# Zero rows that widen mLSTM's small matmuls and local attention's keys to 128 rows, and half of the output weights in attention's tiles

**Profiler page.** One profiled execution on the slowest core, in us unless ns is written; L12 is line 12 of the kernel. 1 busy time (PEld: TensorE's weight loads), 2 busy tenths in 40 slices (PEclk: granted clock), 3 DMA queues, 4 the chain that ended last, 5 costly groups with the idle time before them and its releaser, 6 DMA issues.

```text
span 1778.3 us, 24859 instructions; the slowest of 8 cores (1764.7 to 1778.3 us)
## 1 busy us (share of the span) xinstructions
PE 1625.9 (91%) x8940; PEld 770.2 (43%) x8940; DVE 628.5 (35%) x953; ACT 599.4 (34%) x945; POOL 275.3 (15%) x389
## 2 busy tenths in 40 slices
PE   3699999988889989999999999998788998999997
...
PEclk9899999966996799999999999997699669999999
...
GB/s 181 178 158 160 128 112 84 73 41 51 115 10 48 35 163 76 130 108 91 74 97 147 158 140 90 57 88 40 38 113 27 48 24 158 56 95 72 52 78 95
DMA packets 44654, 164.08 MB, mean 92 GB/s; under 512 B 5486, under 2 KB 14807, under 8 KB 34936
## 3 DMA queue, kind: packets, MB, share of 16 engines
...
HBM read 296.94 MB, written 9.45 MB: 172 GB/s over the span
## 4 chain that ended last, share of the span: by engine, by line
PE 79%; ACT 6%; issue 5%; DMA 4%; DVE 3%; SPq 1%; POOL 1%; ACTq 0%; DVEq 0%; POOLq 0%
PE pp L724 17%; PE pp L706 16%; PE pp L708 16%; PE pp L826 4%; PE pp L1870 4%; PE pp L2071 3%; PE pp L1849 2%; PE pp L2149 2%; DMA sb_xT<-xT 2%; PE pp L820 2%; DMA sb_slot<-wo 2%; PE pp L1852 2%; PE pp L1888 1%; ACT sb_arena L1931 1%; PE pp L1846 1%
## 5 line engine op out<-in xcount | busy, mean ns | idle before, releaser
L706 PE MATMUL pp<-sb_hT,sb_slot 128*128 128x512 bf16 x1408 | 336.6, 382 | 13.9 <-ACT sb_hT L628 13.9
L708 PE MATMUL pp<-sb_hT,sb_slot 128*128 128x512 bf16 x1408 | 333.9, 380 | 0.0
L724 PE MATMUL pp<-sb_arena,sb_slot 128*128 128x512 bf16 x1408 | 306.5, 379 | 4.8 <-DVE sb_arena L759 4.8
L759 DVE TENSOR_TENSOR sb_arena<-sb_arena,pp 128x512 bf16<-128x512 f32 x176 | 120.7, 687 | 504.5 <-ACT sb_arena L745 504.5
L745 ACT ACTIVATE sb_arena<-pp 128x512 f32<-128x512 f32 x176 | 104.6, 596 | 482.3 <-PE pp L708 482.2
L706 PEld LDWEIGHTS pp<-sb_hT,sb_slot 128*128 128x128 bf16 x1408 | 135.9, 98 | 177.6 <-issue 22.3
L708 PEld LDWEIGHTS pp<-sb_hT,sb_slot 128*128 128x128 bf16 x1408 | 138.1, 98 | 167.5 <-issue 2.5
L724 PEld LDWEIGHTS pp<-sb_arena,sb_slot 128*128 128x128 bf16 x1408 | 136.7, 98 | 168.7 <-issue 5.5
L608 ACT ACTIVATE sb_sqb<-sb_xT 128x512 bf16<-128x512 f32 x112 | 64.9, 622 | 315.1 <-DVE sb_xT L682 298.5
L682 DVE SCALAR_TENSOR_TENSOR sb_xT<-pp,sb_Gcoef,sb_xT 128x512 f32<-128x512 f32 x96 | 71.3, 750 | 265.7 <-PE pp L724 233.1
L1870 PE MATMUL pp<-sb_arena 128*128 128x512 bf16 (+3 forms) x272 | 91.3, 433 | 35.5 <-ACT sb_arena L1931 26.9
...
## 6 DMA issues: line engine op xcount, KB each, us to landing
sb_slot<-gu POOLq DMA_DIRECT2D x44, 1024.0 KB, 10.2
...
sb_slot<-dftF POOLq DMA_DIRECT2D x8, 1024.0 KB, 14.9
sb_slot<-dftG POOLq DMA_DIRECT2D x8, 1024.0 KB, 9.5
...
sb_slot<-win POOLq DMA_DIRECT2D x4, 1024.0 KB, 8.9
sb_slot<-wo POOLq DMA_DIRECT2D x4, 1024.0 KB, 15.7
```

The lines of the kernel that those rows point to most:

```text
L706: pe.matmul(pg[:], lhsT=s3[:, k, jj * 128:(jj + 1) * 128], rhs=g.hT[:, k, CH(c)], start=k == 0, stop=k == 7)
L708: i_ = pe.matmul(pu[:], lhsT=s3[:, k, 256 + jj * 128:256 + (jj + 1) * 128], rhs=g.hT[:, k, CH(c)], start=k == 0, stop=k == 7)
L724: i_ = pe.matmul(g.ps[(o + 2) % 6][:], lhsT=s3[:, j, :], rhs=g.aT[:, j, CH(c)], start=j == 0, stop=j == NFF - 1)
L759: dve.tensor_tensor(out=g.aT[:, 2 * i + jj, CH(c)], in0=g.sg[:, u % 3, :], in1=g.ps[2 * (u % 3) + 1][:], op=ALU.mult).then_inc(s["ff_a"])
```

**Old kernel.**

- median of 3 runs: 1781.42 us (1780.57, 1781.42, 2018.79)
- profiled execution: 1779.34 us, span of core 5 1778.3 us
- spans of the cores: 1764.7 us (core 3) to 1778.3 us (core 5)
- PE busy: 1625.9 us, 91% of the span
- DVE, ACT, POOL busy: 628.5, 599.4, 275.3 us
- mean granted clock: 0.916 to 0.923 by core

**Reference program.**

```
x = x + 0.5 * gate2 * swiglu(rmsnorm(x) * (1 + scale1) + shift0)          # FFN1
h = rmsnorm(x) * (1 + scale4) + shift3
u = h @ w_in                                                             # one input projection
y = concat(mlstm_bidir(4 heads of 64), global attention(4 heads, 2 kv heads),
           local attention(window +-128, 4 heads, 2 kv heads, sinks), hyena(FFT convolution, 256 channels))
x = x + gate5 * (y @ w_out)
x = x + 0.5 * gate8 * swiglu(rmsnorm(x) * (1 + scale7) + shift6)          # FFN2
```

**Patch.**

**Zero rows in mLSTM.** The keys `ak` [128, 2, T] become `akp` [128, 4, T]: each head has a tile with its keys in its own 64 rows and zeros in the other 64. The score matmul takes all 128 rows of it, against all rows of the queries' tile, which hold two heads. `pcT` gets 64 zero rows and `selc` 128 rows, so L1252, L1255, L915 and L918 multiply 128 rows. POOL writes the zeros (five memsets, 64 x 1024 each, in each layer), DVE copies the keys in 64-row pieces.

**Zero rows in local attention.** `ks` becomes `ks0` and `ks1`, one for each key head, each with 64 zero rows; L1849's matmul takes 128 rows. ACT copies keys in two pieces, POOL writes two memsets of 64 x 1280, a load of context keys is split in two.

**wo0 out of the slots.** `wo0` leaves PLAN and gets its own tile over attention's output buffers and probabilities. POOL issues its load when attention's last product is done, ahead of hyena's spectra. Each later load in the slots moves one place ahead. The modulation loads of FFN2, whose tile `wo0` overlaps, wait for the 12th output of the output product instead of the first.

A filter semaphore is replaced by DVE's own counter, and `qw` moves to another address. The core of the diff:

```diff
--- before.py
+++ after.py
...
@@ -55,7 +55,7 @@
 PLAN = (["gu0_%d" % i for i in range(11)] + ["dn0_%d" % i for i in range(8)]
-        + ["A1", "A2", "AG", "AS", "D1", "D2", "F0", "F1", "F2", "F3", "G0", "G1", "G2", "G3", "wo0", "wo1"]
+        + ["A1", "A2", "AG", "AS", "D1", "D2", "F0", "F1", "F2", "F3", "G0", "G1", "G2", "G3", "wo1"]
...
@@ -265,12 +265,11 @@
     m.aqT, o = carve(g, o, [128, 2, T], BF16)
-    m.ak, o = carve(g, o, [128, 2, T], BF16)
+    m.akp, o = carve(g, o, [128, 4, T], BF16)
...
     m.kwp, o = carve(g, o, [128, 2, 4, 192], BF16)
-    m.qw, o = carve(g, o, [128, 2, 2, T], BF16)
...
@@ -309,7 +308,7 @@
     a.qs, o = carve(g, o, [128, 2, T], BF16)
-    a.ks, o = carve(g, o, [128, 1280], BF16)
+    a.ks0, o = carve(g, o, [128, 1280], BF16)
...
@@ -320,6 +319,9 @@
     a.PT, _ = carve(g, r2, [128, 3, 1024], BF16)
+
+    a.ks1, _ = carve(g, 12 * 1024, [128, 1280], BF16)
+    g.wo0, _ = carve(g, r2, [128, 4096], BF16)
...
@@ -778,7 +780,7 @@
     if n:
-        g.nc.gpsimd.wait_ge(s["rs_ps"], (3 * l + 1) * 16 + 1)
+        g.nc.gpsimd.wait_ge(s["rs_ps"], (3 * l + 1) * 16 + WO_AT[3, 1] + 1)
...
@@ -901,6 +903,7 @@
         pe.wait_ge(s["ml_pct"], l + 1)
+        pe.wait_ge(s["zeros"], 7 * l + 5)
...
@@ -910,12 +913,12 @@
     pb = g.ps[u % 2 if u < 4 else 7]
-    sel = g.k["selc"][0:24, 16 + (2 * dr + j) * 128:144 + (2 * dr + j) * 128]
+    sel = g.k["selc"][:, 16 + (2 * dr + j) * 128:144 + (2 * dr + j) * 128]
     if dr == 0:
-        x = pe.matmul(pb, lhsT=sel, rhs=m.pcT[0:24, CH(c)], start=True, stop=True)
+        x = pe.matmul(pb, lhsT=sel, rhs=m.pcT[:, CH(c)], start=True, stop=True)
...
         for t in range(4):
-            x = pe.matmul(pb[:, TK(t)], lhsT=sel, rhs=m.pcT[0:24, TK(7 - 4 * c - t)], start=True, stop=True)
+            x = pe.matmul(pb[:, TK(t)], lhsT=sel, rhs=m.pcT[:, TK(7 - 4 * c - t)], start=True, stop=True)
...
@@ -1015,7 +1018,7 @@
     act.wait_ge(s["ml_pt"], l + 1)
-    act.activation(out=m.pcT, in_=g.ps[6].bitcast(BF16)[0:64, :], func=AF.Copy).then_inc(s["ml_pct"])
+    act.activation(out=m.pcT[0:64, :], in_=g.ps[6].bitcast(BF16)[0:64, :], func=AF.Copy).then_inc(s["ml_pct"])
...
@@ -1030,7 +1033,8 @@
         dve.wait_ge(s["ml_pf"], 8 * l + 4 * c + ti + 1)
-        dve.tensor_copy(out=m.ak[:, ti - 2, CH(c)], in_=g.ps[ti % 2][:]).then_inc(s["ml_ak"])
+        dve.tensor_copy(out=m.akp[0:64, 2 * (ti - 2), CH(c)], in_=g.ps[ti % 2][0:64, :])
+        dve.tensor_copy(out=m.akp[64:128, 2 * (ti - 2) + 1, CH(c)], in_=g.ps[ti % 2][64:128, :]).then_inc(s["ml_ak"])
...
@@ -1157,6 +1161,13 @@
     pool.memset(m.parts, 0.0).then_inc(s["ml_mem"])
+    pool.wait_ge(s["ml_mem"], 3 * l + 3)
+    pool.memset(m.pcT[64:128, :], 0.0).then_inc(s["zeros"])
+    for h in range(4):
+        rows = slice(64, 128) if h % 2 == 0 else slice(0, 64)
+        pool.wait_ge(s["zeros"], 7 * l + h + 1)
+        pool.memset(m.akp[rows, h, :], 0.0).then_inc(s["zeros"])
+    pool.wait_ge(s["zeros"], 7 * l + 5)
...
@@ -1249,10 +1260,10 @@
                   rhs=k["maskb"][:].unsqueeze(2).to_broadcast([128, 2, 2, 128]), start=True, stop=False)
-        pe.matmul(v4(pb), lhsT=m.pcT[:, TK(i)], rhs=k["selc"][0:64, 8 + y:16:2].unsqueeze(2).to_broadcast([64, 4, 128]),
+        pe.matmul(v4(pb), lhsT=m.pcT[:, TK(i)], rhs=k["selc"][:, 8 + y:16:2].unsqueeze(2).to_broadcast([128, 4, 128]),
...
         for n in range(4):
-            x = pe.matmul(pb[:, TK(n)], lhsT=k["selc"][0:64, 2 * n + y:2 * n + y + 1].to_broadcast([64, 128]), rhs=m.pcT[:, TK(i)],
+            x = pe.matmul(pb[:, TK(n)], lhsT=k["selc"][:, 2 * n + y:2 * n + y + 1].to_broadcast([128, 128]), rhs=m.pcT[:, TK(i)],
...
@@ -1269,10 +1280,8 @@
         for y in range(2):
-            rows = slice(64 * y, 64 * y + 64)
-            x = pe.matmul(g.ps[2 + y][:, TK(n)], lhsT=m.ak[rows, n % 2, TK(t)], rhs=m.aqT[rows, n % 2, TK(t)], start=True, stop=True)
-            if n == 3:
-                x.then_inc(s["ml_sp"])
+            x = pe.matmul(g.ps[2 + y][:, TK(n)], lhsT=m.akp[:, 2 * (n % 2) + y, TK(t)], rhs=m.aqT[:, n % 2, TK(t)], start=True, stop=True)
+    x.then_inc(s["ml_sp"])
...
@@ -1609,7 +1618,8 @@
     else:
-        act.activation(out=a.ks[:, cols], in_=ko, func=AF.Copy).then_inc(s["p_kc"])
+        act.activation(out=a.ks0[0:64, cols], in_=ko[0:64, :], func=AF.Copy).then_inc(s["p_kc"])
+        act.activation(out=a.ks1[64:128, cols], in_=ko[64:128, :], func=AF.Copy).then_inc(s["p_kc"])
...
@@ -1747,14 +1757,20 @@
         if n == 7:
-            pool.dma_start(out=a.ks[:, 0:256], in_=d["skT"][l]).then_inc(s["ld_at"], 16)
+            pool.dma_start(out=a.ks0[0:64, 0:256], in_=d["skT"][l, 0:64]).then_inc(s["ld_at"], 16)
+            pool.dma_start(out=a.ks1[64:128, 0:256], in_=d["skT"][l, 64:128]).then_inc(s["ld_at"], 16)
+    pool.wait_ge(s["p_tp"], 6 * l + 6)
+    pool.memset(a.ks0[64:128, :], 0.0).then_inc(s["zeros"])
+    pool.wait_ge(s["zeros"], 7 * l + 6)
+    pool.memset(a.ks1[0:64, :], 0.0).then_inc(s["zeros"])
+    pool.wait_ge(s["zeros"], 7 * l + 7)
...
-LD_AT = 16 * 11
+LD_AT = 16 * 12
...
@@ -1829,13 +1845,14 @@
     if x == 0:
-        pe.wait_ge(s["p_kc"], 6 * l + 6)
+        pe.wait_ge(s["p_kc"], 8 * l + 8)
...
         pe.wait_ge(s["p_fs"], 6 * l + 6)
+        pe.wait_ge(s["zeros"], 7 * l + 7)
...
@@ -1845,8 +1862,7 @@
         else:
-            rows = slice(64 * (h // 2), 64 * (h // 2) + 64)
-            k = pe.matmul(o, lhsT=a.ks[rows, TK(mt)], rhs=a.qs[rows, h % 2, qs], start=True, stop=mt < 2)
+            k = pe.matmul(o, lhsT=(a.ks1 if h // 2 else a.ks0)[:, TK(mt)], rhs=a.qs[:, h % 2, qs], start=True, stop=mt < 2)
...
@@ -2120,6 +2136,10 @@
     pool, s, h = g.nc.gpsimd, g.s, g.h
+
+    pool.wait_ge(s["m_pv"], NX * (l + 1))
+    pool.wait_ge(s["st_v1"], 64 * (l + 1))
+    pool.dma_start(out=g.wo0, in_=g.w["wo"][l, 0]).then_inc(s["ld_wo"], 16)
...
@@ -2129,7 +2149,7 @@
         pool.tensor_tensor(out=h.Y[:, ft, 1, :], in0=PQ[:, 0, :], in1=PQ[:, 1, :], op=ALU.add).then_inc(s["h_y1"])
-    for nm in ("G3", "wo0", "wo1", "gu2_0", "gu2_1"):
+    for nm in ("G3", "wo1", "gu2_0", "gu2_1", "gu2_2"):
...
@@ -2139,9 +2159,12 @@
     for o, (dt, c) in enumerate(WO_ORDER):
-        nm = "wo%d" % (dt // 4)
-        s3 = slot3(g, l, nm)
-        pe.wait_ge(*landed(g, l, nm))
+        if dt < 4:
+            s3 = g.wo0.rearrange("p (k n) -> p k n", k=8)
+            pe.wait_ge(s["ld_wo"], 16 * (l + 1))
+        else:
+            s3 = slot3(g, l, "wo1")
+            pe.wait_ge(*landed(g, l, "wo1"))
...
```

More of the change, by code:

```diff
@@ L186, in tensors @@
     for nm, shp in (("lp", [128, NL, LPW]), ("cflags", [128, 4]), ("ident", [128, 128]), ("blockones", [128, 128]),
-                    ("tri", [128, 3, 128]), ("maskb", [128, 256]), ("selc", [64, 528]), ("ropeP", [128, 128]), ("ropeCS", [128, 2, T]), ("swamask", [128, 8, 384]),
+                    ("tri", [128, 3, 128]), ("maskb", [128, 256]), ("selc", [128, 528]), ("ropeP", [128, 128]), ("ropeCS", [128, 2, T]), ("swamask", [128, 8, 384]),
                     ("gmQ", [64, T]), ("gmK", [64, 1280]), ("fw1", [33, 128]), ("fw2", [128, 128]), ("fw3", [128, NL, 256]),
@@ L289, in arena_views @@
     m.wkm, o = carve(g, o, [128, 8, 8])
+    m.qw, o = carve(g, o, [128, 2, 2, T], BF16)
     assert o <= 72 * 1024
@@ L345 @@
 SEMS = ("ld_x0 ld_x1 ld_c ld_b ld_k ld_kb k_pool k_dve k_sc ld_w0 ld_w1 ld_w2 ld_w3 ld_ms0 ld_ms1 ld_ms2 ld_ms3 ld_ms4 ld_ms5 ld_ms6 ld_ms7 mod_mm mod_a mod_g "
-        "fl_d ld_f ld_fw ld_wn fl_b fl_pe fl_a fl_w fl_zh nm_sq nm_mm nm_ln nm_rs nm_mul nm_h ff_gu ff_sg ff_a rs_ps rs_x v_own "
-        "st_o ml_mem ml_pf ml_aq ml_ak ml_gp ml_gt ml_lf ml_cum ml_x ml_pc ml_pt ml_pct ml_wkl ml_wk ml_dec ml_dc ml_wb ml_we ml_qw0 ml_qw1 "
+        "fl_d ld_f ld_fw ld_wn fl_pe fl_a fl_w fl_zh nm_sq nm_mm nm_ln nm_rs nm_mul nm_h ff_gu ff_sg ff_a rs_ps rs_x v_own "
+        "st_o ml_mem zeros ml_pf ml_aq ml_ak ml_gp ml_gt ml_lf ml_cum ml_x ml_pc ml_pt ml_pct ml_wkl ml_wk ml_dec ml_dc ml_wb ml_we ml_qw0 ml_qw1 "
         "ml_st ml_av ml_mf ml_em ml_es ml_sc ml_scl ml_tk ml_kt ml_sg ml_go ml_va ml_e0 ld_C0 "
@@ L350 @@
         "k_rope ld_cs ld_at ld_sm a_es p_f p_ra p_sq p_ss p_ln p_rs p_rp p_tb p_tg p_u p_tp p_fg p_fs p_kc p_v p_vo p_va p_one "
-        "st_k0 st_k1 st_v0 st_v1 m_qk m_ex m_pv m_rd m_ln m_rs m_nd h_pf h_raw h_id h_st h_zf h_zb h_tp h_zt h_zh "
+        "st_k0 st_k1 st_v0 st_v1 m_qk m_ex m_pv m_rd m_ln m_rs m_nd ld_wo h_pf h_raw h_id h_st h_zf h_zb h_tp h_zt h_zh "
         "hy_f h_zc h_pa h_y0 h_pq h_y1 hy_g h_yb h_ym "
@@ L430, in pool_start @@
     pool.dma_start(out=k["maskb"].rearrange("p a b -> p (a b)"), in_=g.d["maskb"]).then_inc(s["ld_kb"], 16)
-    pool.dma_start(out=k["selc"][0:64, :], in_=g.d["selc"]).then_inc(s["ld_kb"], 16)
+    pool.dma_start(out=k["selc"][:], in_=g.d["selc"]).then_inc(s["ld_kb"], 16)
 def pe_filter(g, t):
@@ L481, in dve_filter @@
     y = f.rr[:, t % 2, :]
-    dve.tensor_tensor(out=y, in0=g.ps[2 + t % 4], in1=f.fb3.rearrange("p a b -> p (a b)"), op=ALU.add).then_inc(s["fl_b"])
```

(11 more changed lines are left out.)

1 line of the change is left out of this document (removed).

**After the run.** The edit saved 3.5% of the run time.

The changed kernel took 1719.96 us (median of 4, 1716.94 to 1923.2) against 1782.62 (median of 4), a ratio of 0.9647 with an interval of 0.9624 to 0.967: 63 us faster. Forecast were 1711 us and a range of 1698 to 1736.

The account below looks back on a forecast made before the run. PE, busy for 91% of the span, was taken as the bound, its clock as the question. Gains 21.2 + 2.0 + 6.7 + 4.5 = 34.4 us a layer, 68.8 in two: 1779.3 - 68.8 = 1711 us, range 1698 to 1736.

Parts of the forecast that it names:

- The mechanism: In local attention and mLSTM's loop, matmul shape sets PE's clock; 128 rows, zeros included, bring 2.4 GHz.
- Local attention: Local stage: from 55.7 to 34.5 us at full clock, a gain of 21.2 us a layer.
- 6.3 + 0.7: PE's waiting in local attention: 6.3 us over 24 steps, plus 0.7 for the last global head's reciprocal.
- the 0.26 of global attention: Waiting per step in local attention, 0.26 us, taken from global attention's 10.6 us in about 40 steps.
- Hyena's first products: First F products after local attention: 4.0 us at 0.50 become 2.0, a gain of 2.0 a layer.
- a clock that falls at the hand-over: Bound for hyena's first F products: no gain if the clock falls between local attention and hyena.
- mLSTM's loop: First to eighth mask product, 41.3 us before: gain 9.4 - 1.3 - 1.4 = 6.7 us a layer.
- The pairs: mLSTM's scores lose their pairing of two 64-row heads: 0.2 us a chunk at full clock, 1.4 in seven chunks.
- The first interval: mLSTM's first chunk runs at the low clock after PE's 4.54 us idle time: 1.3 us lost.
- Memsets and copies: Added zero writes on POOL and key copies on DVE: cost nothing; uncovered copies would be 2.8 us a layer.
- Output weights: Output product after hyena: starts 2.8 us earlier, its first part 1.7 faster; gain 4.5 us a layer.
- Rival A: wo0's transfer holds up its queue; the wait returns at G or wo1: 1720 us, chance 0.08.

Follow-up runs that it names:

- the fillers: Changed kernel plus matmuls nobody reads where PE idles: only ahead of hyena's first products 1719.51 us, at all the tried places 1709.09 us.
- pairs run: Changed kernel with only mLSTM's score matmuls put back to pairs of 64 rows, with one key tile and its copies: 1719.47 us, ratio 0.9668.
- the repeat: The changed kernel measured once more, nothing altered, as base for the kernels with filler matmuls: ratio 0.9654 against the kernel before.
- filler N: Changed kernel plus fourteen unread matmuls in each feed-forward stage but the first, where PE waits for normalized tokens: 1714.02 us, ratio 0.9628.
- the output weights alone: Kernel before with only wo0's earlier load and what follows from it in the queue; all matmuls as before: 1773.68 us, ratio 0.9984.

**Why the prediction was right, and where not.**

The mechanism held: rows of zeros raised TensorE's clock in both stages, to 1.00 and 0.92, each by its own rows. The rule of the Trainium skill that I had weighed ("TensorE: Matmul & The Clock Gate", Part 1, What's actually happening), that the clock goes by how busy the engine has been, would have left local attention as it was; it was busy for 99% at 0.51 and is busy for 72% at 1.00. Where PE idles ahead of a stretch, the rule of the Trainium skill and the trace agree: with the fillers, which kept it busy, hyena's first products went from 0.60 to 1.00.

- *Local attention*, forecast 21.2 a layer: 19.2 and 19.4. The stage is 36.2 us, not 34.5. The step that was mis-sized is the wait: PE idles 36.2 - 25.9 = 10.3 us, where I had 6.3 + 0.7. Of this 1.6 is the wait for the last global head (DVE's L2011, behind the reciprocal) in place of 0.7, and the other 8.7 us in 24 steps are 0.36 a step, not the 0.26 of global attention. PE's own 25.9 us in place of 27.5 hid a part of it. ACT is busy for 30.48 of 36.2, 84%, where I had said about 90%. The step costs 3.8 us in two layers.
- *Hyena's first products*, forecast 2.0 a layer: none on core 5 (48.1 to 48.4, 48.5 to 48.3). This step failed. I had named the case, a clock that falls at the hand-over, as a bound, but taken the other: the last unit's chain of exponentials and products leaves PE idle just ahead of F, and a faster PE idles longer there, 0.56 and 1.34 us where it was 0.69. That costs 4.1 us in two layers. Where the clock stayed up by chance, as on two cores in layer 1, the first nine products did take 1.7 us less.
- *mLSTM's loop*, forecast 6.7: 7.4 and 7.2. The sum is close, but its parts are not, so that is partly luck. The pairs cost nothing at the full clock (pairs run), where I had taken off 1.4. The first interval, for which I had taken off 1.3 us, was the shortest, 3.60 us: the low clock behind the wait at the loop's start (366.2 to 369.6) was over before the first mask product. Two intervals were longer than I had them. The last took 6.95 us, not 5.05. It had taken 7.15 before, as my own rows say (407.86 to 415.0), and I had put the interval ahead of it in its place. And the fourth took 5.55 us at 0.69: PE now waits for POOL's weighted keys, which were early while the chunk was slow. The mask products of all eight chunks, and a wait in the loop of the kernel after (engine, line waited for: us, times, longest):

```profile
L1379 DVE TENSOR_TENSOR sb_arena<-pp,sb_arena x8: 1214/1215/1225, 371.0 to 404.9; 128x1024 bf16<-128x1024 f32 x8
...
PE pp L1250 <- POOL sb_arena L1200: 9.5, 5, 4.6
```

  4.6 of them is the wait at the loop's start, which was there before; the other four, 4.8 us, are new, and one of them, 1.95 us, stands ahead of the low clock of 383.3 to 386.7. That low clock costs little: on core 2 in layer 1 of the repeat, which kept 1.00, the fourth interval took 3.93 us, but the fifth 5.24 where core 5 above has 4.34, and the loop 33.1 against 33.9.
- *Memsets and copies*, forecast nothing: nothing. From FFN1's last product to the spreading products, where mLSTM's copies and memsets lie, core 5 takes 43.4 and 43.2 us before, 43.2 and 41.4 after; the stretch from the loop to attention, where those of the local keys lie, has 51.2 and 51.4 us before, 51.4 and 51.5 after.
- *Output weights*, forecast 4.5: 2.7 + 1.7 and 2.5 + 1.7. `wo1` came in time. Then FFN2 of layer 0 took 2.1 us more, most of it by the clock behind its wait, which the run with filler N gave back (1.8). I had called nothing late next there. On the median core the two FFN2 took 2.7 and 1.8 us more.
- *Rival A* gives the measured 1720 us, but by another mechanism: there is no wait for the output weights. Its number is right by accident. Its other sign, a wait for G's matrices of over 1 us, did show on core 5 (1.3 and 1.2, against 0.6 and 0.8 before). But this wait varies from core to core, from 0 to 2.0 us before and from 0 to 2.7 after, the median core has 0.25 and 0.8 before, 0.4 and 0.75 after, and with the output weights alone core 5 has none. So no run shows that the load of `wo0` causes it.

On core 5 the sum is off by 68.8 - 63.6 = 5.2 us: local attention 3.8, F 4.1, FFN2 2.1, the output weights 0.4, less 1.2 for the loop and 4.0 for stretches that I had not counted (the start, 2.2; FFN1 of layer 1, 1.6; small ones). These two vary between runs of one kernel (in the repeat the median core has 359.2 and 289.5), so their help is luck. Core 0 then ends 5.0 us behind core 5 in the profiled run; it started its first FFN1 product at 62.8 us, against 60.8 before, and which core is last changes between runs (core 5 again in the repeat).
